# Stage boundaries of a two-layer encoder skewed by token tile, with fp32 router logits

### Which function is being tuned?

```python
for l in range(DEPTH):
    h = rms_norm(x, pre_mix_g[l])
    y = token_mixer(h, ...)
    x = x + rms_norm(y, post_mix_g[l])
    h = rms_norm(x, pre_ffn_g[l])
    y = swiglu(h, ...) if l % 2 == 0 else moe_swiglu(h, router_w, ...)
    x = x + rms_norm(y, post_ffn_g[l])
# moe_swiglu: logits = h @ router_w + router_b; top 2 of 8; softmax over the two
```

### What does the change do?

Three boundaries are changed. Behind each output projection or down projection TensorE now finishes tile 0 with the last units, then tile 1 with the same units; at the next stage the first three units run for tile 0 and then for tile 1 (`first_three`). VectorE forms the next input x + y/rms, times the gain, by quarters (`tile_out`, `next_x`), and TensorE only transposes it. VectorE's order around a boundary is written out in `boundary`. GpSimd's share of the boundary, the joint gain and the diagonals are gone. The router takes fp32 products with x transposed and router weights times the gain, in place of four fp32r products each. Two units' `lo` move behind the third boundary's first half, and in the expert loop the pick of the next expert's rows is issued one unit later. Its core:

```diff
...
-                        if j == GX - 2 and x % GROUP_UNITS == 3 and not last:
+                        if j == GX - 2 and x % GROUP_UNITS == 4 and not last:
...
+            square_out(0, Z[0], 1)
+            evict_hT(2, 0, 0, 0)
+            hi(DENSE_AT + 1)
+            square_out(0, Z[0], 3)
+            evict_hT(2, 0, 1, 2)
             hi(DENSE_AT + 2)
-            squares_of_x(2)
+            square_of_x(2, 0)
+            square_of_x(2, 2)
+            evict_hT(2, 0, 2, 1)
+            square_of_x(2, 1)
+            evict_hT(2, 0, 3, 3)
+            square_of_x(2, 3)
...
+            hi(MOE_AT + 1)
+            square_out(2, Z[1], 1)
+            square_out(2, Z[1], 3)
+            square_of_x(6, 0)
+            square_of_x(6, 2)
+            evict_xT(0)
+            evict_xT(2)
+            square_of_x(6, 1)
+            evict_xT(1)
+            square_of_x(6, 3)
+            evict_xT(3)
+            token_high(0)
+            token_high(1)
...
+            def rms_out(k, t):
+                dve.wait_ge(sq_done, 4 * (2 * k + 1) + 2 * t + 2)
+                one = slice(t, t + 1)
+                link(nc.vector.scalar_tensor_tensor(st[:, 1, one], sq[:, t:t + 1], D * RMS_EPS, sq[:, t + 2:t + 3],
+                                                    ALU.add, ALU.add))
+                rsqrt(rstd[:, 1, one], st[:, 1, one], st[:, 3, one], st[:, 0, one], 5, 1)
...
-            def next_input(load_pre, load_post):
-                dve.wait_ge(pre_loaded, 16 * load_pre)
-                dve.wait_ge(post_loaded, 16 * load_post)
-                for t in range(NT):
-                    nc.vector.tensor_tensor(xn[:, t, :], x_res[:, t, :], gain_pre[:, :], ALU.mult)\
-                        .then_inc(xn_begun, 1)
-                nc.vector.tensor_tensor(gain_pre[:, :], gain_pre[:, :], gain_post[:, :], ALU.mult)\
-                    .then_inc(xn_begun, 1)
...
-                rms(n, rstd[:, 1, :])
-                for t in range(NT):
-                    nc.vector.tensor_scalar(diag[:, t, :], ident, rstd[:, 1, t:t + 1], None, ALU.mult)\
-                        .then_inc(diag_ok, 1)
-                for q in range(posted, 3):
-                    times_post(n, q, old)
-                urgent = n == 5
-                if urgent:
-                    take(0)
-                    take(1)
-                evict_hT(m, new, 0)
-                evict_hT(m, new, 1)
-                if urgent:
-                    take(2)
-                    take(3)
-                else:
-                    take(0)
-                evict_hT(m, new, 2)
-                evict_hT(m, new, 3)
-                if not urgent:
-                    for q in range(1, 4):
-                        take(q)
-                if ahead is not None:
-                    lo(ahead)
...
+            def next_x(k, q):
+                dve.wait_ge(post_ok, 4 * k + POS[q] + 1)
+                residual(y_post, q)
+                if k < 2:
+                    dve.wait_ge(x_ready, 4 * k + POS[q] + 1)
+                    nc.vector.tensor_tensor(quarter(xn, q), quarter(x_res, q), gain_pre[:, (q // 2) * CW:(q // 2 + 1) * CW],
+                                            ALU.mult).then_inc(xn_ready, 1)
+            def tile_out(k, base, t):
+                if t == 0:
+                    dve.wait_ge(post_loaded, 16 * (k + 1))
+                    if k < 2:
+                        dve.wait_ge(pre_loaded, 16 * (k + 3))
+                times_post(k, base, t)
+                rms_out(k, t)
+                next_x(k, t)
+                times_post(k, base, 2 + t)
+                next_x(k, 2 + t)
+            def boundary(k, base, first):
+                tile_out(k, base, 0)
+                if k == 0:
+                    lo(first)
+                evict_hT(k + 2, 0, 0, 0)
+                lo(first + 1)
+                evict_hT(k + 2, 0, 1, 2)
+                lo(first + 2)
+                tile_out(k, base, 1)
+                evict_hT(k + 2, 0, 2, 1)
+                evict_hT(k + 2, 0, 3, 3)
+                rms(2 * k + 2, rstd[:, 0, :])
...
+                lo(MOE_AT + 1)
+                def gate_rows():
...
+                pack(gate_rows)
...
-            boundary(1, 2, Z[0], 0, 2, DENSE_AT + 2)
+            boundary(0, Z[0], DENSE_AT)
             dense()
-            next_input(4, 2)
             rest(GD, (GD - 1) % 2)
             lo(MIX_AT[1])
-            lo(MIX_AT[1] + 1)
-            for q in range(3):
-                times_joint(3, q, 4)
-            boundary(3, 3, 4, 0, 0, MIX_AT[1] + 2)
-            dve.wait_ge(rw_h, 1)
-            nc.vector.tensor_tensor(rw_lo[:, :, :], rw[:, :, :], rw_hi[:, :, :].bitcast(F32), ALU.subtract)\
-                .then_inc(rw_l, 1)
+            boundary(1, 4, MIX_AT[1])
+            dve.wait_ge(small_loaded, 64)
+            nc.vector.tensor_tensor(rwg[:, :, :], rw[:, :, :], gch[:, :].unsqueeze(2).broadcast_to([P, KD, NE]), ALU.mult)\
+                .then_inc(rwg_ok, 1)
...
+            tile_out(2, Z[1], 0)
+            lo(MOE_AT)
+            tile_out(2, Z[1], 1)
+            rms(6, rstd[:, 0, :])
+            nc.vector.tensor_copy(st[:, 4, :], rstd[:, 0, :]).then_inc(rstd_ok, 1)
...
-            def next_hT(k, base):
-                pe.wait_ge(id_ok, 1)
-                pe.wait_ge(xn_begun, 3 * k + 2)
-                for q in range(4):
-                    nc.tensor.matmul(bank[base + q][:, :], ident_r[0:1, :], ident_r[0:1, 1:2].broadcast_to([1, CW]),
-                                     start=True, stop=False)
-                    for i in range(4):
-                        c0 = (q // 2) * CW + i * P
-                        nc.tensor.matmul(bank[base + q][:, i * P:(i + 1) * P], xn[:, q % 2, c0:c0 + P], ident,
-                                         start=False, stop=False)
-                pe.wait_ge(diag_ok, NT * (k + 1))
-                pe.wait_ge(joint_ok, 3 * (k + 1))
-                for q in range(4):
-                    if q == 3:
-                        pe.wait_ge(fourth_ok, 2 * k + 1)
-                    for i in range(4):
-                        c0 = (q // 2) * CW + i * P
-                        last = nc.tensor.matmul(bank[base + q][:, i * P:(i + 1) * P], y_joint[:, q % 2, c0:c0 + P],
-                                                diag[:, q % 2, :], start=False, stop=i == 3)
-                    last.then_inc(hT_ps, 1)
+            def next_hT(k, q):
+                pe.wait_ge(xn_ready, 4 * (k + 1) + POS[q] + 1)
+                transposed(xn, 0, q)
+            def part_up(dst, u, like, h, t):
+                for i in range(4):
+                    wh, wl = weights(like, i)
+                    rows = slice(t * P, (t + 1) * P)
+                    k = 4 * h + i
+                    last = three(dst, hT_hi[:, k, rows], hT_lo[:, k, rows], wh, wl, k == 0, k == KD - 1)
+                return last
+            def first_three(k, u, dst, third):
+                for t in range(NT):
+                    for j in range(3):
+                        if t == 0:
+                            pe.wait_ge(lo_ready, u + j + 1)
+                        if j < 2:
+                            pe.wait_ge(hT_lo_ok, 4 * (k + 2) + POS[t + 2 * j] + 1)
+                        elif third:
+                            pe.wait_ge(post_ok, 4 * k + 2 * t + 1)
+                        last = part_up(dst[2 * (j // 2) + t], u + j, u + j, j % 2, t)
+                        if t:
+                            last.then_inc(unit_used, 1)
+                        if (t, j) == (0, 2):
+                            next_hT(k, 1)
+                        if (t, j) == (1, 0):
+                            next_hT(k, 3)
+            def route_T(q):
+                pe.wait_ge(x_ready, 4 * 2 + POS[q] + 1)
+                transposed(x_res, 4, q)
...
+                for t in range(NT):
+                    last = out_part(0, t)
+                last.then_inc(unit_used, 1)
+                merge_turn(1)
+                for j in range(1, 4):
+                    last = out_part(j, 0)
+                    if j > 1:
+                        last.then_inc(out_ps, 1)
+                for j in range(1, 4):
+                    out_part(j, 1).then_inc(unit_used, 1)
+                    if j > 1:
+                        if l:
+                            route_T(2 * (j - 2))
+                        else:
+                            next_hT(0, 2 * (j - 2))
...
+                for t in range(NT):
+                    for g in (GD - 2, GD - 1):
+                        u = DENSE_AT + 3 * GD - 2 + (g - GD + 2)
+                        if t == 0:
+                            pe.wait_ge(gT_l, g + 1)
+                            pe.wait_ge(lo_ready, u + 1)
+                        for h in range(2):
+                            last = down_part(u, g % 2, t, h, False, g == GD - 1)
+                            if g == GD - 1 and (t, h) != (1, 1):
+                                last.then_inc(out_ps, 1)
```

(183 more changed lines are left out.)

194 lines of the change are left out of this document (73 added, 121 removed).

### What did one profiled run look like?

The page is one execution under the profiler, slowest core; times in us unless marked ns, Lnnn a source line. Parts: engine busy times, 40 slices in busy tenths (PEclk is TensorE's granted clock), DMA queues, the critical chain, the costliest instruction groups (busy, mean ns, idle before and its releaser), DMA issues.

```text
span 1493.2 us, 18893 instructions
## 1 busy us (share of the span) xinstructions
PE 1472.5 (99%) x6810; PEld 1218.7 (82%) x6810; DVE 1180.5 (79%) x957; ACT 958.5 (64%) x754; POOL 17.1 (1%) x27
## 2 busy tenths in 40 slices
PE   8999999999999999999999999999999999999997
PEld 7888888888888888888888888888888888887885
DVE  5667654557667888888888898888888888888887
ACT  5444444335444577777777777777777777777774
POOL 1000000000000000000000000000000000000000
PEclk9999999999999999999999999999999999999999
DMA  9644455554555199999999999999999999998993
GB/s 373 223 170 171 170 195 184 181 196 170 183 176 173 50 379 373 359 355 375 376 353 369 371 356 363 373 366 346 375 367 355 368 367 356 369 377 320 370 370 129
DMA packets 62481, 442.60 MB, mean 296 GB/s; under 512 B 7057, under 2 KB 7057, under 8 KB 9569
## 3 DMA queue, kind: packets, MB, share of 16 engines
q1 hardware_dynamic: 60624, 435.87, 77.0%
q0 software_dynamic: 1808, 6.08, 1.2%
HBM read 440.87 MB, written 1.05 MB: 296 GB/s over the span
## 4 chain that ended last, share of the span: by engine, by line
PE 94%; DVE 2%; ACT 2%; issue 1%; DMA 1%; ACTq 0%; SPq 0%; DVEq 0%
PE bank L1141 29%; PE bank L1143 29%; PE bank L1142 29%; PE bank L1414 1%; DVE w_lo L665 1%; ACT w_hi L382 1%; PE bank L1162 1%; DMA x_res<-x 1%; PE bank L1171 1%; PE bank L1378 0%; PE bank L1232 0%; PE bank L1221 0%; PE bank L1450 0%; PE bank L1179 0%; PE bank L1452 0%
## 5 line engine op out<-in xcount | busy, mean ns | idle before, releaser
L665 DVE TENSOR_TENSOR w_lo<-raw,w_hi 128x2048 fp32r<-128x2048 f32 x413 | 939.9, 2290 | 241.7 <-ACT w_hi L382 240.7
L382 ACT ACTIVATE w_hi<-raw 128x2048 fp32r<-128x2048 f32 x413 | 789.6, 1916 | 218.7 <-PE bank L1143 208.7
L1141 PE MATMUL bank<-w_hi,hT_hi 128*128 128x512 f32 x1360 | 537.6, 395 | 4.4 <-DVE w_lo L665 4.4
L1143 PE MATMUL bank<-w_hi,hT_lo 128*128 128x512 f32 x1360 | 530.2, 390 | 0.0
L1142 PE MATMUL bank<-w_lo,hT_hi 128*128 128x512 f32 x1360 | 529.7, 389 | 0.0
L1141 PEld LDWEIGHTS bank<-w_hi,hT_hi 128*128 128x128 f32 x1360 | 255.5, 188 | 58.1 <-issue 3.7
L1143 PEld LDWEIGHTS bank<-w_hi,hT_lo 128*128 128x128 f32 x1360 | 255.3, 188 | 54.2
L1142 PEld LDWEIGHTS bank<-w_lo,hT_hi 128*128 128x128 f32 x1360 | 255.6, 188 | 51.0
L1141 PE MATMUL bank<-w_hi,gT_hi 128*128 128x512 f32 x536 | 209.9, 392 | 0.0
L1143 PE MATMUL bank<-w_hi,gT_lo 128*128 128x512 f32 x536 | 208.8, 390 | 0.0
L1142 PE MATMUL bank<-w_lo,gT_hi 128*128 128x512 f32 x536 | 208.5, 389 | 0.0
(11 more groups left out here) (178 smaller groups left out, 658.6 us busy)
## 6 DMA issues: line engine op xcount, KB each, us to landing
raw<-units_b SPq DMA_DIRECT2D x336, 1024.0 KB, 6.0
raw<-units_a SPq DMA_DIRECT2D x77, 1024.0 KB, 4.8
gain_pre<-gains POOLq DMA_DIRECT2D x4, 512.0 KB, 4.0
gain_post<-gains POOLq DMA_DIRECT2D x4, 512.0 KB, 4.3
x_res<-x SPq DMA_DIRECT2D x2, 512.0 KB, 9.2
gain_pre<-ln_gb POOLq DMA_DIRECT2D x2, 512.0 KB, 6.4
out<-x_res SPq DMA_DIRECT2D x4, 256.0 KB, 2.1
ws<-w_spatial POOLq DMA_DIRECT2D x2, 256.0 KB, 7.4
```

What stands on the lines that cost most here:

```text
L382: nc.scalar.activation(w_hi[:, like % SPLIT, :], raw[:, like % RAW, :], ACT.Copy).then_inc(hi_ready, 1)
L665: nc.vector.tensor_tensor(w_lo[:, like % SPLIT, :], raw[:, like % RAW, :], w_hi[:, like % SPLIT, :].bitcast(F32), ALU.subtract).then_inc(l ...
L1141: nc.tensor.matmul(dst, xh, wh, start=start, stop=False)
L1143: return nc.tensor.matmul(dst, xl, wh, start=False, stop=stop)
```

### What were the times without the change?

| what | value |
|---|---|
| median of three runs | 1496.95 us |
| profiled execution, its own time | 1494.97 us |
| its span | 1493.2 us |
| PE, DVE, ACT busy | 1472.5, 1180.5, 958.5 us |
| stretch of the first boundary (mixer 0 to dense) | 148.36 to 157.72 us |
| stretch of the second (dense to mixer 1) | 342.80 to 352.18 us |
| last product of mixer 1, first product of the gather | 483.72, 506.64 us |
| first expert product | 514.43 us |
| stage of the experts, to the end | 975.6 us of the span, PE busy 961.4 us |

### What did the forecast say?

TensorE was taken to bound the kernel, busy almost all of the span. Gains of 5 us (two boundaries), 5.5 us (router) and 1 us (later pick) sum to 11.5 us, giving 1485.5 us, range 1480 to 1493 us.

### Did it help?

Change in run time: -0.2%.

The changed kernel takes 1494.11 us (median of 20 runs, 1491.34 to 1502.25) against 1497.67 us before (20 runs beside them, 1494.90 to 1500.36): ratio 0.998, 95% interval 0.9972 to 0.9988. It is faster by 0.2%; the forecast was 0.8%. The profiled execution spans 1489.5 us, where before it was 1493.2 us.

What follows compares the result with a forecast made beforehand.

Steps and rivals of the forecast that it cites:

- 10.5 us that the forecast gave to boundaries and router: First two boundaries and router: 5 us for both boundaries plus 5.5 us at the router.
- TensorE does 7.6 us less at each of two boundaries: First two boundaries: 9.4 us of clearing, identity and diagonal products go, sixteen transposes of 1.8 us remain; 7.6 us off each.
- About 5 us of it come back as waits: First two boundaries: TensorE waits on VectorE's order return 5.0 us each time, leaving net 2.5 us per boundary.
- The four waits: Each boundary, TensorE: 0.7 us for tile 1's first quarter, 2.1 its low half, 1.4 next quarter, 0.4 first gated product.
- a loss of 0.5 us: First two boundaries: tile 0's input comes almost in time, 0.5 us lost.
- The second boundary gains 2.5 us too: Second boundary: same set of products as the first, so net 2.5 us per boundary, 5 us for both.
- At the router 7 us are saved and 1.5 us lost behind it: Router: 1/rms of new x ready after 9 us, not 16; 7 us saved, 1.5 us return in the packing.
- The loss in the packing behind the router: Packing behind the router: 1.5 us return because a low half and the gate rows now stand inside it.
- The later pick takes 1 us of TensorE's 4.4 us of waits for low halves: Later pick: can take 1 us of the 4.4 us that TensorE waits for low halves.
- The way to lose: All three boundaries: VectorE's order stalls TensorE beyond the 7.6 us removed, late low halves delay lead-in; about 1501 us, slower 0.04.

### Why the forecast of 1485.5 us missed 1494.11 us

**The main cause.** The change's parts at the stage boundaries bring nothing, because TensorE's clock falls where they took products away from it. The kernel with only the boundaries and the router changed took 1496.71 us, ratio 0.9995 (0.9983 to 1.0007). The kernel before with only the pick (what is done for the next expert's rows) moved one unit later took 1494.41 us, ratio 0.9975 (0.9965 to 0.9984). So the measured 0.2% is the pick's, as far as the runs can tell. Where the boundaries' gain went is shown by filling TensorE's new holes, the stretches in which it waits, with identity products, which compute nothing: with that alone the kernel went from 1494.11 to 1488.50 us, ratio 0.9946 (0.9929 to 0.9962). That is about 6 us below the kernel with the pick alone, and about 6 of the 10.5 us that the forecast gave to boundaries and router. The rest was overrated in the forecast's own sums, for the most part at the router, where a fall of the clock stays as well.

**TensorE does 7.6 us less at each of two boundaries: right.** The clearing, identity and diagonal products took 9.4 us; the sixteen transposes take 1.8 us.

**About 5 us of it come back as waits: nearly right.** The four waits were forecast at 0.7, 2.1, 1.4 and 0.4 us behind a loss of 0.5 us; the trace has 0.51, 2.06, 1.41, 0.46 and 0.35 us at the first boundary. So such a plan, read from durations, held to 0.2 us for each wait. One of them had another reason than VectorE's order, which the forecast gave: the 1.41 us are TensorE's own order, which transposes the last quarter at 163.60 us, 3.5 us after it was formed, while VectorE idles. And the first boundary gained 1.6 us, not 2.5: a product's record lasts 0.39 us while the next one follows 0.23 us after it, so each listed wait hides about a further 0.16 us of lost pace, 0.8 us for five. Some 0.4 us stay unplaced.

**The second boundary gains 2.5 us too: wrong, it gained 0.2 us.** The holes are nearly the same, but in the profiled execution the granted clock falls to 0.50 at 354 us, at the end of the hole of 2.06 us. The eight products from there take 3.4 us up to the next one's start, where the same ones at the first boundary take 1.95 us. That is 1.5 us. With the holes filled, the clock read 1.00 there and the boundary gained 1.7 us.

**At the router 7 us are saved and 1.5 us lost behind it: this is the step that failed, by the most.** The stretch from the last product of mixer 1 to the first of the gather took 23.45 us against 22.7 us before, so nothing was saved. Two things stand in place of the 7 us.

The first is the clock, which the forecast put at nothing. The kernel before had TensorE busy here with dense products (full 128 x 128 blocks), and its clock read 1.00 throughout. Now TensorE waits 2.5 us, then runs products of eight columns for 1.9 us, and the clock falls; its mean over the stretch is 0.71. TensorE's fixed groups of identity products take up to twice as long at 1.2 GHz as at 2.4 GHz (0.23 against 0.12 us a record) and stand ahead of the transposes and of the counts in TensorE's order. Filling only that hole cut the stretch to 19.75 us without touching the order.

The second is the path to 1/rms of the new x. The forecast had it ready 9 us after the last product in place of 16 us. It was ready after 12.5 us, and after 12.0 us with the hole filled. The last quarter of x is there 5.2 us after that product, but its squares stand in ScalarE's order behind an eviction, the copy of transposed x out of PSUM. This eviction waits 3.96 us for transposes that TensorE does only behind its first identity products. About 4 us of the 7 stayed out even with the hole filled, by this path and by the falls of the clock that stay; how the two share them is not shown, as no other order was tried.

The loss in the packing behind the router was 0.65 us, less than the 1.5 us forecast. With the holes filled it was 1.5 us; why it came out smaller in the changed kernel stays open.

The page "TensorE: Matmul & The Clock Gate" of the Trainium skill, section "What's actually happening", says that "the default state is throttled, and activity releases the throttle". The trace agrees: the clock of 1.00 before went with the products that the change takes away, it fell at the second boundary and at the router where they were gone (at the first boundary it did not), and identity products in their place held it at the second boundary. Counting such a busy stretch as time to be saved, with no price for its clock, was the mistake of the forecast.

**The later pick takes 1 us of TensorE's 4.4 us of waits for low halves: right in kind, too small.** An expert takes 120.2 us and not 120.65 us, and the expert loop as a whole is 3.0 us shorter. With only the pick moved, eight of the nine waits are gone and the longest stays (2.5 us before, 3.8 us in that profile). The eight that went listed 1.9 us in all; again the waits show less than the pace they cost.

**The way to lose was put at VectorE's order stalling TensorE.** That isn't what happened; the stalls at the first two boundaries came out nearly as planned. The rival that mattered, the clock, wasn't named. It also goes with a wider spread: over the 20 runs of the changed kernel the mean granted clock of a run goes from 0.994 to 0.985, and the time from 1491.43 to 1502.25 us with it, some 1.2 us for each thousandth. Its mean is 0.991 against 0.996 for the kernel before. With only the pick moved, the mean clock stays at 0.996.

**What stays open.** One fall of the clock remains in every version with the new router, somewhere between 492 and 504 us. In the version with identity products among the logits, and the holes filled as well, the earlier fall was gone (the clock read 1.00 from 486 to 490 us), but not this one, and the stretch was still 19.85 us. What lets it fall there, behind the second group of logits, was not tried by itself. Nor was an order in which the identity products stand behind the transposes, or the squares ahead of the eviction.

### What carries over to other kernels?

Before taking products off TensorE, look at the granted clock of that stretch and ask what TensorE does in their place. Here it was holes of 2.06 and 2.5 us, the second with a run of eight-column products behind it. In such a case put the loss of clock into the sum as a term of its own, and try filling the hole with dummy products that end before the awaited data comes. Then follow the chain through every engine's order: a small step that stands behind an eviction waits for all that the eviction waits for. And when a large edit carries a small one along, run each alone: here one step issued a unit later in a loop brought as much as the whole change, and the rewriting of three boundaries nothing beside it.

### What was not expected of the hardware?

The clock fell after a hole of only 2.06 us at the second boundary, and not after the same hole at the first, in one and the same execution. It is so in the profiles of two further kernels that leave these holes open: the one with only the router's hole filled, and the one with the pick put back. That a hole is harmless in one place says nothing of the same hole in another; what tells the two apart stays open.

The chain for 1/rms on tiny tiles took 3.8 us at the first boundary of the kernel before, yet 2.7 us for the new x at its router. The timelines of VectorE and GpSimd before show what differs:

```profile
150.36 0.72 DVE L685 SCALAR_TENSOR_TENSOR rstd<-st,rstd 128x2 f32<-128x2 f32 x1
...
151.61 0.70 DVE L685 SCALAR_TENSOR_TENSOR rstd<-st,rstd 128x2 f32<-128x2 f32 x1
...
152.84 0.16 DVE L685 SCALAR_TENSOR_TENSOR rstd<-st,rstd 128x2 f32<-128x2 f32 x1
```

```profile
149.80 1.26 POOL L344 TENSOR_TENSOR mix<-mix,gain_pre 128x512 f32<-128x512 f32 x1 [91.70 <-ACT mix L407]
151.03 1.26 POOL L346 TENSOR_TENSOR mix<-mix,gain_post 128x512 f32<-128x512 f32 x1
```

An operation on two elements with two tensor inputs lasts 0.7 us while GpSimd multiplies, and 0.16 us after; it ends when the GpSimd operation does. The Trainium skill, page "SBUF — State Buffer", section "SBUF: two separate sides", describes the port pair that the two engines share as an exclusive lock held for the whole instruction, for VectorE operations with two SBUF inputs too; the trace agrees. The change removes that loss with GpSimd's work.
